# x held times the inverse of rstd during each FFN, P5 ahead of P2, and block sums of the first two units of a stretch on VectorE

**Profile.** The page is one execution under the profiler, slowest core; times in us unless marked ns, Lnnn a source line. Parts: engine busy times, 40 slices in busy tenths (PEclk is TensorE's granted clock), DMA queues, the critical chain, the costliest instruction groups (busy, mean ns, idle before and its releaser), DMA issues.

```text
span 898.7 us, 17078 instructions
## 1 busy us (share of the span) xinstructions
PE 869.0 (97%) x6943; PEld 852.2 (95%) x6943; DVE 680.1 (76%) x1047; ACT 434.1 (48%) x694; POOL 98.7 (11%) x92
## 2 busy tenths in 40 slices
PE   9999899999999997999999999998999999999888
PEld 8999899999999997999888999998899999999888
DVE  7975499889998973645886787854998899889632
ACT  8642265545555542434753565522655455545310
POOL 0000111111111100012422001001111111111000
PEclk9999999999999997999999999999999999999989
DMA  8332866678667821522312618428666877577231
GB/s 290 93 107 71 232 154 168 144 195 220 155 137 204 199 72 40 185 86 69 112 51 62 176 29 223 126 71 232 161 160 153 203 210 168 139 199 186 71 95 72
DMA packets 64973, 128.46 MB, mean 143 GB/s; under 512 B 5472, under 2 KB 20960, under 8 KB 64896
## 3 DMA queue, kind: packets, MB, share of 16 engines
q1 hardware_dynamic: 48208, 98.16, 33.2%
q0 software_dynamic: 14960, 26.74, 19.3%
q10 hardware_dynamic: 1728, 2.48, 0.8%
HBM read 123.42 MB, written 3.60 MB: 141 GB/s over the span
## 4 chain that ended last, share of the span: by engine, by line
PE 82%; DVE 7%; DMA 5%; issue 3%; ACT 2%; SPq 0%; DVEq 0%; ACTq 0%
PE ps L707 17%; PE ps L828 17%; PE ps L830 16%; PE ps L829 16%; PE ps L910 11%; DMA full<-gu 5%; DVE wlo L1732 2%; PE ps L1079 1%; PE ps L1061 1%; ACT whi L1310 1%; PE ps L1070 1%; DVE hlo L1852 1%; DVE hfull L1831 1%; DMA xT<-x 1%; DVE hid L1804 1%
## 5 line engine op out<-in xcount | busy, mean ns | idle before, releaser
L828 PE MATMUL ps<-xhi,whi 128*128 128x260 f32 (+1 forms) x1092 | 314.7, 288 | 15.4 <-ACT u4c L1334 5.4
L830 PE MATMUL ps<-xhi,wlo 128*128 128x260 f32 (+1 forms) x1092 | 313.0, 287 | 0.0
L829 PE MATMUL ps<-xlo,whi 128*128 128x260 f32 (+1 forms) x1092 | 312.7, 286 | 0.0
L828 PEld LDWEIGHTS ps<-xhi,whi 128*128 128x128 f32 x1092 | 208.5, 191 | 18.4 <-DVE wlo L1732 6.7
L1732 DVE TENSOR_TENSOR wlo<-full,whi 128x1024 fp32r<-128x1024 f32 (+1 forms) x165 | 210.7, 1304 | 0.0
L829 PEld LDWEIGHTS ps<-xlo,whi 128*128 128x128 f32 x1092 | 208.7, 191 | 0.0
L830 PEld LDWEIGHTS ps<-xhi,wlo 128*128 128x128 f32 x1092 | 208.6, 191 | 0.0
L829 PE MATMUL ps<-hlo,whi 128*128 128x268 f32 (+1 forms) x336 | 95.6, 285 | 0.0
L828 PE MATMUL ps<-hhi,whi 128*128 128x268 f32 (+1 forms) x336 | 95.5, 284 | 0.1
L830 PE MATMUL ps<-hhi,wlo 128*128 128x268 f32 (+1 forms) x336 | 95.4, 284 | 0.0
L2317 POOL DMA_DIRECT2D full<-gu x39 | 47.0, 1206 | 440.4 <-DMA full<-gu 440.4
(11 more groups left out here) (212 smaller groups left out, 1511.1 us busy)
## 6 DMA issues: line engine op xcount, KB each, us to landing
full<-gu SPq DMA_DIRECT2D x78, 512.0 KB, 4.7
full<-gu POOLq DMA_DIRECT2D x39, 512.0 KB, 6.0
full<-d SPq DMA_DIRECT2D x32, 384.0 KB, 3.7
full<-gu SPq DMA_DIRECT2D x39, 256.0 KB, 4.6
full<-d POOLq DMA_DIRECT2D x16, 384.0 KB, 5.4
full<-d SPq DMA_DIRECT2D x8, 768.0 KB, 4.2
raw<-w_in SPq DMA_DIRECT2D x10, 512.0 KB, 3.9
raw<-gu SPq DMA_DIRECT2D x8, 512.0 KB, 4.9
```

Source lines behind the costliest of these rows:

```text
L828: nc.tensor.matmul(dst, whi_t, mhi_t, start=(first and pr == 0), stop=False, skip_group_check=True)
L829: nc.tensor.matmul(dst, whi_t, mlo_t, start=False, stop=False, skip_group_check=True)
L830: last = nc.tensor.matmul(dst, wlo_t, mhi_t, start=False, stop=(pr == pairs - 1), skip_group_check=True)
```

**Old kernel.**

- time, median of 2 runs: 897.96 us (897.55 to 898.38)
- the profiled execution's time, its span: 900.53 us, 898.7 us
- mean granted TensorE clock: 0.985
- busy: TensorE, VectorE, ScalarE: 869.0 us (97%), 680.1 us (76%), 434.1 us (48%)
- chain that ended last: PE 82%, DVE 7%, DMA 5%, issue 3%, ACT 2%
- TensorE's idle time, two largest groups: 15.4 us ahead of the Strassen units' first matmuls, 9.4 us ahead of the whole down products

**Reference program.**

```python
def _half_ffn(x, norm_g, w_gate, w_up, w_down):
    h = _rmsnorm(x, norm_g)          # x * rsqrt(mean(x*x) + eps) * g
    return x + 0.5 * ((jax.nn.silu(h @ w_gate) * (h @ w_up)) @ w_down)
```

**Modification.** Three things. (1) During an FFN, x is held as x / rstd: `make_std` inverts rstd, `x_to_std` multiplies each of the eight tiles of x by it beside the first whole stretch, h is used unscaled (`make_hid` and `plain_hid` write their tiles where the splits read them; ScalarE moves the two early tiles of parts 1 and 2), and `add_down` and `last_down` multiply by rstd after the last part. (2) P5 is run ahead of P2, and the load of the blocks that P2 reads waits for it. (3) In the first two units of a stretch of Strassen units (at the start of an FFN and after the whole units of part 0) VectorE adds the two block sums that the accumulating DMA made.

```diff
             elif strassen(s, v - 1):
-                names = [("P1", v), ("P7", v), ("P3", v - 1), ("P6", v), ("P4", v - 1), ("P2", v), ("P5", v)]
+                names = [("P1", v), ("P7", v), ("P3", v - 1), ("P6", v), ("P4", v - 1), ("P5", v), ("P2", v)]
             else:
-                names = [("P1", v), ("P7", v), ("P6", v), ("P2", v), ("P5", v)]
+                names = [("P1", v), ("P7", v), ("P6", v), ("P5", v), ("P2", v)]
...
+def sum_by_transfer(s, v):
+    return strassen(s, v) and v >= 2 and (strassen(s, v - 1) and strassen(s, v - 2))
+def transfer_sums(s, v):
+    return sum(sum_by_transfer(t, w) and w % 3 == v % 3
+               for t in range(s + 1) for w in range(len(PLAN[t]) if t < s else v))
+def first_sums(s, v):
+    return sum(strassen(t, w) and not sum_by_transfer(t, w)
+               for t in range(s + 1) for w in range(len(PLAN[t]) if t < s else v))
+def ahead(f):
+    return f in [FIRST[p] + i for p in (1, 2, 3) for i in range(AHEAD)]
+def hids(s, f):
+    return (KF - PLAIN[0]) * s + f - PLAIN[s] + 1
...
+    def tile_of(s, f):
+        n, c0, p = STAGES[s]["n"], STAGES[s]["c0"], part_of(f)
+        t = f - FIRST[p]
+        if ahead(f):
+            return hid2[:, t, c0:c0 + 2 * n]
+        return hfull7[:, t // 2, (t % 2) * 2 * n:(t % 2 + 1) * 2 * n] if SPREAD[p] else hfull[:, t, c0:c0 + 2 * n]
+    def part_read(engine, s, p):
+        if SPREAD[p]:
+            last = PLAN[s].index(("spread", p, 3))
+            engine.wait_ge(products, product_no(s, last, "P4"))
+        else:
+            engine.wait_ge(unit_done, whole_unit(s, p, KD - 1) + 1)
...
             sp.dma_start(full[:, r, 1:5:3, 0:w], src[:, 2:3, :].to_broadcast([P, 2, w])).then_inc(c_loaded[r], 16)
+            if strassen(s, v - 3):
+                sp.wait_ge(products, product_no(s, v - 3, "P2"))
...
                     p4(s, v - 1)
+                p5(s, v)
                 p2(s, v)
-                p5(s, v)
...
         def hi_a(s, v):
-            k, w = 16 * (slot_uses(s, v) + 1), width(s, v)
-            act.wait_ge(a_loaded[v % 3], k)
-            act.wait_ge(g_added[v % 3], k)
+            w = width(s, v)
+            act.wait_ge(a_loaded[v % 3], 16 * (slot_uses(s, v) + 1))
+            if sum_by_transfer(s, v):
+                act.wait_ge(g_added[v % 3], 16 * (transfer_sums(s, v) + 1))
+            else:
+                act.wait_ge(added, first_sums(s, v) + 1)
...
         def tile_hi(s, f):
             n, c0, t = STAGES[s]["n"], STAGES[s]["c0"], f - FIRST[part_of(f)]
-            act.wait_ge(hscaled, KF * s + f + 1)
-            nc.scalar.copy(hhi[:, t, c0:c0 + 2 * n], hfull[:, t, c0:c0 + 2 * n]).then_inc(hhi_ready, 1)
+            if f < PLAIN[s]:
+                act.wait_ge(evacuated, STAGES[s]["ea"] + 2 * f + 2)
+            else:
+                act.wait_ge(hid_made, hids(s, f))
+            if ahead(f):
+                part_read(act, s, part_of(f) - 1)
+            nc.scalar.copy(hhi[:, t, c0:c0 + 2 * n], tile_of(s, f)).then_inc(hhi_ready, 1)
+        def move_tile(s, f):
+            n, t = STAGES[s]["n"], f - FIRST[part_of(f)]
+            act.wait_ge(hid_made, hids(s, f))
+            part_read(act, s, part_of(f) - 1)
+            nc.scalar.copy(hfull7[:, 0, t * 2 * n:(t + 1) * 2 * n], tile_of(s, f)).then_inc(hmoved, 1)
...
                     silu_0(s, v)
+                if unit[0] == "gate" and unit[1] in (FIRST[1] + 2, FIRST[2] + 2):
+                    move_tile(s, unit[1] - 2)
+                    move_tile(s, unit[1] - 1)
...
             dve.wait_ge(b_loaded[r], k)
-            dve.wait_ge(g_added[r], k)
+            if sum_by_transfer(s, v):
+                dve.wait_ge(g_added[r], 16 * (transfer_sums(s, v) + 1))
+            else:
+                dve.wait_ge(c_loaded[r], k)
+                nc.vector.tensor_tensor(full[:, r, 1:5:3, 0:w], full[:, r, 1:5:3, 0:w], full[:, r, 0:7:6, 0:w], ALU.add
+                                        ).then_inc(added, 1)
+                dve.wait_ge(added, first_sums(s, v) + 1)
...
         def make_hid(s, v):
             u, c0, n, f = unit_no(s, v), STAGES[s]["c0"], STAGES[s]["n"], PLAN[s][v][1]
-            cols = slice(c0, c0 + 2 * n)
+            cols, p = slice(c0, c0 + 2 * n), part_of(f)
+            if p and f == FIRST[p] + AHEAD:
+                part_read(dve, s, p - 1)
...
             dve.wait_ge(up0_taken, u + 1)
-            nc.vector.tensor_tensor(hid2[:, f % 2, cols], upn[:, cols], gate[:, cols], ALU.mult).then_inc(hid_made, 1)
+            nc.vector.tensor_tensor(tile_of(s, f), upn[:, cols], gate[:, cols], ALU.mult).then_inc(hid_made, 1)
...
-        def scale_tile(s, f):
-            n, c0, p = STAGES[s]["n"], STAGES[s]["c0"], part_of(f)
-            cols, t = slice(c0, c0 + 2 * n), f - FIRST[p]
-            if t == 0 and p in (1, 2, 3):
-                if SPREAD[p - 1]:
-                    last = [v for v, unit in enumerate(PLAN[s]) if unit == ("spread", p - 1, 3)][0]
-                    dve.wait_ge(products, product_no(s, last, "P4"))
-                else:
-                    dve.wait_ge(unit_done, whole_unit(s, p - 1, KD - 1) + 1)
-            dve.wait_ge(hid_made, (KF - PLAIN[0]) * s + f - PLAIN[s] + 1)
-            if SPREAD[p]:
-                dst = hfull7[:, t // 2, (t % 2) * 2 * n:(t % 2 + 1) * 2 * n]
-            else:
-                dst = hfull[:, t, cols]
-            nc.vector.tensor_tensor(dst, hid2[:, f % 2, cols], rstd[:, cols], ALU.mult).then_inc(hscaled, 1)
+        def x_to_std(s, d):
+            n, c0 = STAGES[s]["n"], STAGES[s]["c0"]
+            cols = slice(c0, c0 + 2 * n)
+            dve.wait_ge(std_made, s + 1)
+            nc.vector.tensor_tensor(xT[:, d, cols], xT[:, d, cols], std[:, cols], ALU.mult).then_inc(x_in_std, 1)
+        def make_std(s):
+            n, c0 = STAGES[s]["n"], STAGES[s]["c0"]
+            cols = slice(c0, c0 + 2 * n)
+            nc.vector.reciprocal(std[:, cols], rstd[:, cols]).then_inc(std_made, 1)
         def pair_sums(s, f):
...
             t = hfull7[:, k, 0:7 * n].rearrange("p (b n) -> p b n", n=n)
-            dve.wait_ge(hscaled, KF * s + f + 1)
+            if k == 0:
+                dve.wait_ge(hmoved, 2 * (2 * s + part_of(f)))
+            else:
+                dve.wait_ge(hid_made, hids(s, f))
...
             dve.wait_ge(hhi_ready, 10 * s + (f if p == 0 else 4 + t) + 1)
-            nc.vector.tensor_tensor(hlo[:, t, cols], hfull[:, t, cols], hhi[:, t, cols].bitcast(F32), ALU.subtract
+            nc.vector.tensor_tensor(hlo[:, t, cols], tile_of(s, f), hhi[:, t, cols].bitcast(F32), ALU.subtract
...
             dve.wait_ge(silu_ready, PLAIN[0] * s + f + 1)
-            nc.vector.scalar_tensor_tensor(out=halves(hid2[:, f % 2, cols], n), in0=banks[:, :, 0:n], scalar=-1.0,
+            nc.vector.scalar_tensor_tensor(out=halves(hfull[:, f, cols], n), in0=banks[:, :, 0:n], scalar=-1.0,
...
                                            ).then_inc(evacuated, 1)
-            dve.wait_ge(evacuated, STAGES[s]["ea"] + 2 * f + 2)
-            nc.vector.tensor_tensor(hfull[:, f, cols], hid2[:, f % 2, cols], rstd[:, cols], ALU.mult
-                                    ).then_inc(hscaled, 1)
...
             x_d = xT[:, d, cols]
-            dve.wait_ge(unit_done, whole_unit(s, p, d) + 1)
-            if s + p:
+            dst = x_d
+            if p == 0:
+                dve.wait_ge(x_in_std, KD * s + d + 1)
+            else:
...
                 dst = ybuf[:, d % 2, :]
-            else:
-                dst = x_d
-            nc.vector.scalar_tensor_tensor(out=halves(dst, n), in0=pair[d % 2][:, :, 0:n], scalar=-0.5,
-                                           in1=halves(x_d, n), op0=ALU.mult, op1=ALU.add).then_inc(x_added, 1)
+            dve.wait_ge(unit_done, whole_unit(s, p, d) + 1)
+            add = nc.vector.scalar_tensor_tensor(out=halves(dst, n), in0=pair[d % 2][:, :, 0:n], scalar=-0.5,
+                                                 in1=halves(x_d, n), op0=ALU.mult, op1=ALU.add)
+            if p == 0:
+                add.then_inc(x_added, 1)
+                return
+            add.then_inc(x_summed, 1)
+            dve.wait_ge(x_summed, KD * s + d + 1)
+            nc.vector.tensor_tensor(dst, dst, rstd[:, cols], ALU.mult).then_inc(x_added, 1)
...
                 else:
+                    dve.wait_ge(y_sent[1], 16 * (KD // 2 - 1))
                     dve.wait_ge(half_done, 1)
-                    dve.wait_ge(y_sent[1], 16 * (KD // 2 - 1))
                 nc.vector.scalar_tensor_tensor(out=ybuf[:, 1, out], in0=pair[1][:, h, 0:n], scalar=-0.5,
-                                               in1=xT[:, KD - 1, cols], op0=ALU.mult, op1=ALU.add).then_inc(x_added, 1)
+                                               in1=xT[:, KD - 1, cols], op0=ALU.mult, op1=ALU.add).then_inc(x_summed, 1)
+                dve.wait_ge(x_summed, 2 * KD + h)
+                nc.vector.tensor_tensor(ybuf[:, 1, out], ybuf[:, 1, out], rstd[:, cols], ALU.mult
```

(21 more changed lines are left out.)

**Effect.** Slower: a run takes 2.0% more time than it did.

The changed kernel takes 917.67 us (median of 11 runs, 913.3 to 920.94), the kernel before 899.39 us (10 runs). The ratio is 1.0196, 95% interval 1.0171 to 1.0221: slower by about 2% (the interval reaches to both sides of 2%) and above the forecast range of 886 to 908 us, where no change to speak of was forecast.

What follows compares the result with a forecast made beforehand. With TensorE busy for 97% of the span, only its idle time (about 30 us) and the slower clock after long waits could be won. 898 - 11 of gains + 10.5 of losses gave about 897 us, range 886 to 908.

Steps and rivals of the forecast that it cites:

- the sums on VectorE: Down products to first weights: data some 2 us sooner than by transfer, slow clock avoided; 3.5 us at two places, 7 us.
- h left unscaled: Dropping h's scaling (0.71 us a tile) shortens chains: about 3 us ahead of last down products, perhaps 1 us ahead of first.
- P5, moved ahead of P2: In units splitting a pair of h, P2 no longer covers u2c: about 1 us wait in each of 12, counted 10 us.
- 0.45 us at the end: At the kernel's end, the last multiplication by rstd adds 0.45 us; other multiplications of x have slack.
- The chain ahead of the last down products: TensorE waits 7.1 us for hlo, two times; scaling stood on that chain twice per place, so about 3 us won.

**Why the prediction was wrong.**

The prediction was 897 us: 11 us won by the sums on VectorE and by h left unscaled, 10 us lost because P5, moved ahead of P2, would wait for ScalarE's copy u2c, and 0.45 us at the end. The measured time is 917.67 us against 899.39 us.

- **The main cause.** P5 ahead of P2 makes the kernel slower. With P2 put first again and all else as changed, the kernel took 889.86 us; with this order alone put into the kernel before, 934.18 us against 899.55 us. It costs 27.8 us in the changed kernel. In the profiles TensorE is idle 49.1 us with the new order and 23.7 us with the old one, and the waits are for u2c (23.5 us against 0.9) and for wlo, the low parts of the weights (4.7 us against none). All that it spares TensorE in these traces is 1.9 us of waits for the output of up.
- **The gains were nearly right in sum, not in their parts.** Without the new order the change wins 9.7 us (889.86 against 899.55 us) of the 11 forecast. The block sums on VectorE alone win 8.2 us where 7 were forecast: the wait behind the accumulating transfer goes, and so does the slow clock behind it (0.92 to 1.00 from 100 to 122 us). Half of that waiting was not in the forecast: waits for u2c fell by 3.2 us, but waits for VectorE's additions to x, which stood behind the same transfer, by 3.7 us. The chain ahead of the last down products gave less than the 3 us forecast: the two waits there for the low parts of h fell from 7.1 to 5.8 us together, since one multiplication, not two, left each wait, and the waits for u4c (ScalarE's other copy, which P3 needs) fell by 0.6 us. What x held times the inverse of rstd wins beside the sums, 891.39 - 889.86 = 1.5 us by medians of separate kernels, is within their intervals, so the 4 us forecast for it (3 ahead of the last down products, 1 ahead of the first) are not shown. That 9.7 comes near 11 is in part luck.
- **The step that failed** is the size of the order's loss: "about 1 us of wait in each of 12 such units, of which I count 10 us" (the units that split a pair of tiles of h on VectorE). The units were the right ones and the reason was right as far as it went. In them TensorE waits 1.07 to 1.71 us for u2c, 16.0 us in all. But the prediction counted one wait in one unit from the slack of the kernel before, and put at nothing what the order does elsewhere. Six more waits for u2c (7.5 us, 23.5 us in all) came where P2 no longer covers it: four in the first units of stretches, behind VectorE's block sums, and two behind a cast on ScalarE that waits for a load. And there are 4.7 us of waits for wlo, 3.2 us of them in the four units in which VectorE waits for ScalarE to move the early tiles (6.2 us), the rest behind the new reciprocal of rstd (3.39 us), which VectorE makes after P2's later end.
- **What the runs put in its place.** In the old order P2 ends before P5 does: VectorE takes its output, ScalarE makes silu, while P5 runs. In the new order P2 stands behind P5 on TensorE, and a closed loop arises: P2's end, VectorE's taking of its output, the sums and splits that follow on VectorE, its taking of the gate's second half, silu, u2c, P5, P2. In one unit that splits a pair this took 11.70 us, while the seven products take 10.4 us. With P2 first again the same unit was nearly as long on VectorE (11.35 us), but the next one was shorter (9.11 us) and made up for it, so that TensorE did not wait. With P5 first VectorE must wait for P2 at the end of the short unit, and the long one is no longer made up for: the two took 22.09 us in place of 20.46. The evidence for the loop is in taking links out with the order of P5 and P2 unchanged: u2c ahead of silu on ScalarE gave 905.68 us, the pair sums ahead of P2's output on VectorE (with the moves of the early tiles earlier too) 906.0 us, both (with u2c ahead of the next cast too) 904.26 us, and u4c ahead of silu as well 895.8 us. These moves, all of places in the queues of ScalarE and VectorE, bring back 21.9 of the 27.8 us. About 1.9 us of that is at places where the old order waits too, and no run made the moves with P2 first. For the other 5.9 us no cause was shown; in the trace they are waits for the output of up for the most part (7.0 us against 1.9 with P2 first).
- **VectorE's idle time.** VectorE is idle 37.7 us in all waiting for P2 in the changed kernel, 1.2 us in the kernel before. That is not the multiplication that went: with the order alone, and h still scaled, it waits 41.5 us for P2, and with the order undone, and h unscaled, 1.3 us. What the missing multiplication does is shorten the loop: over the 12 units TensorE waits 20.5 us for u2c with it and 16.0 us without.

The Trainium skill's page PSUM — Partial Sum Buffer, section Engine vs sequencer instructions, says that the queues of ScalarE, VectorE and GpSimd are strictly first in, first out. The traces agree: in the changed kernel ScalarE was idle 2.15 us before silu of the gate's second half, with u2c behind it; with u2c put ahead, the copy ran at 144.03 us, 1.69 us before that silu (145.72).

**What to carry to other kernels.**

When two products on TensorE change places, list for each what its end releases on the other engines, and follow that until it comes back to TensorE: if the product moved back now stands behind one that waits on its own release, a loop is closed. Where it is longer than the unit's products, TensorE waits for the difference, here in the 12 units that split a pair; and an engine that made up for a long unit with a short one can no longer do so. Slack read from the old trace is not enough, since the producers of the late operand move with the order. A change of several parts is best priced part by part: here two parts won 9.7 us together and the third lost 27.8 us.

**What the runs showed of the hardware.**

Six waits for u2c of 1.07 to 1.71 us between 120 and 300 us, 7.8 us in all, left TensorE's clock at full speed: the changed kernel's granted clock is 1.00 in every stretch of 20 us there. In the kernel before, TensorE waited 2.69 us until 113.66 us and 2.36 us until 622.07 us, and the granted clock was 0.50, which is 1.2 GHz, from 114 to 116 us and from 622 to 625 us; over the 8 us from 114 us on it was 0.84. So in these stretches the short waits brought no slow clock with them and the long ones did, and taking those away won the clock beside the waits: with the sums on VectorE alone the granted clock was 1.00 after the first whole units (100 to 122 us) and after those of the second FFN (604 to 632 us), where the kernel before had 0.92 and 0.94 (612 to 642 us).
